# Gate products as four fp32 quarter-array matmuls, a new order of the first loads, and decayed keys on ScalarE

### What is the reference?

```python
def _rglru(xb, conv_buf, h0, pos0, conv_w, conv_b, w_r, b_r, w_i, b_i, lam):
    ...
    xg = conv.reshape(B, T, LRU_BLOCKS, LRU_BLOCK_W)          # 8 blocks of 64
    r = jax.nn.sigmoid(jnp.einsum('btnd,nde->btne', xg, w_r).reshape(B, T, W) + b_r)
    i = jax.nn.sigmoid(jnp.einsum('btnd,nde->btne', xg, w_i).reshape(B, T, W) + b_i)
    log_a = -LRU_C * r * jax.nn.softplus(-lam)
    a = jnp.exp(log_a)
    u = mult * i * conv                                       # mult from log_a
    _, h = lax.associative_scan(_lin_combine, (a, u), axis=1)

def _layer(x, ...):                                           # x is 1024 wide
    proj = rmsnorm(x) @ w_in                                  # 1024 x 4608
    qa, ka, va, ga, xb, gb, qc, kc, vc, gc = split(proj)
    oa = retention(qa, ka, va)        # state: sum over chunks of (decay * k)^T v
    ob = _rglru(xb, ...)
    oc = window_attention(qc, kc, vc)
    return x + concat[oa * silu(ga), ob * silu(gb), oc * silu(gc)] @ w_out
```

### What does the change do?

The gates: no cut into parts. The four 64x64 blocks of a job (two gates, two blocks) lie side by side in one 128x128 tile, each is one fp32 matmul of 64 rows by 64 columns, and each writes half of the partitions of a gate bank. The input gate's halves come out swapped, so ScalarE reads each half apart (one activation more per job) and writes it to the other half. The weights are 256 KB instead of 512 KB and are no longer a piece of the feed; `conv_cut` is gone, and with it two VectorE instructions per job.

The first pieces: the second part of the first weight unit comes before the chunk `x` of the previous block; half-step 0 does four steps of the own chunk, half-step 1 four steps of the previous one; the sample rows of that unit come one half-step later. The ring has seven buffers.

The retention: the decayed keys `k_dec` are written by ScalarE (four activations) instead of VectorE (one instruction), and the transposes and scores of the own keys, the chunk states and what hangs on them come one half-step later.

```diff
-SAMPLE_AT = {0: [(0, 0), (0, 1)], 1: [(0, 2)], 2: [(0, 3)]}
+SAMPLE_AT = {1: [(0, 0), (0, 1)], 2: [(0, 2)], 3: [(0, 3)]}
...
-FEED = [("x", OWN_X, 0, -1), ("w", 0, 0, -1), ("x", 0, 0, -1), ("w", 0, 1, 0), ("x", OWN_X, 1, 0), ("x", 0, 1, 0), ("w", 0, 2, 0),
+FEED = [("x", OWN_X, 0, -1), ("w", 0, 0, -1), ("w", 0, 1, -1), ("x", 0, 0, -1), ("x", OWN_X, 1, 0), ("x", 0, 1, 0), ("w", 0, 2, 0),
         ("w", 0, 3, 1)]
...
-    if _u == U["gB"]:
-        FEED += [("g", None, None, 24)]
...
-RING = 6
+RING = 7
...
             def main(hs):
+                if hs == 0:
+                    wait_cut(feed_index("x", OWN_X, 0))
+                    pe.wait_ge(S_["first_hi"], 1)
+                    pe.wait_ge(S_["first_lo"], 1)
+                    products(ob, 0, None, (0,))
+                    wait_cut(feed_index("w", 0, 0))
+                    products(ob, 0, None, (1,))
+                    wait_cut(feed_index("w", 0, 1))
+                    products(ob, 0, None, (2, 3)).then_inc(S_["hs_done"], 1)
+                    return
+                if hs == 1:
+                    wait_cut(feed_index("x", 0, 0))
+                    products(st, 0, 0, range(4)).then_inc(S_["hs_done"], 1)
+                    return
...
             def lru_gates(n):
-                pe.wait_ge(S_["cv_lo_set"], n + 1)
+                pe.wait_ge(S_["conv_set"], n + 1)
...
-                w, f = seg_len(n), JOBS[n][1]
-                hi, lo = (part[:, 0:w] for part in conv_parts(n))
-                for gate, bank in enumerate((g0, g1)):
-                    cols = slice(gate * P, (gate + 1) * P)
-                    mm = three_pass(bank[:, 0:w], wg_hi[:, f, cols], wg_lo[:, f, cols], hi, lo, True, True)
+                w, f, cv = seg_len(n), JOBS[n][1], job_rows(n)[0]
+                low, high = slice(0, HALF), slice(HALF, P)
+                for bank, rows, gate, out in ((g0, low, 0, low), (g1, low, 1, high), (g1, high, 1, low), (g0, high, 0, high)):
+                    mm = pe.matmul(bank[out, 0:w], wg[rows, f, gate, :], cv[rows, 0:w], start=True, stop=True, skip_group_check=True)
                 mm.then_inc(S_["gates_done"], 1)
...
-                if hs == 32:
+                if hs == 33:
                     pe.wait_ge(S_["k_own_set"], 1)
                     turn_heads("k_own", k_own)
...
-                i = (hs - HS_KV - 5) // 4
-                if hs % 4 == 3 and 0 <= i < NCH - 1:
+                i = (hs - HS_KV - 6) // 4
+                if hs % 4 == 0 and 0 <= i < NCH - 1:
                     chunk_state(i)
...
-                act.activation(i[:, 0:w], g1[:, 0:w], ACT.Tanh, bias=half_b[:, H + f:H + f + 1], scale=0.5).then_inc(
-                    S_["gates_read"], 1)
+                for out, rows in ((slice(0, HALF), slice(HALF, P)), (slice(HALF, P), slice(0, HALF))):
+                    act.activation(i[out, 0:w], g1[rows, 0:w], ACT.Tanh, bias=half_b[rows, H + f:H + f + 1], scale=0.5).then_inc(
+                        S_["gates_read"], 1)
...
+            def key_rows(i):          # ScalarE
+                main_done(("k", i))
...
+                for h in range(H):
+                    at = KV_CHUNKS[i] * H + h
+                    ins = act.activation(head(k_dec[:, i % 2, :], h), head(bank_of(("k", i)), h), ACT.Copy, scale=sck[:, at:at + 1])
...
-            def conv_cut(n):
-                cv, w, (hi, lo) = job_rows(n)[0], seg_len(n), conv_parts(n)
...
-                dve.tensor_copy(hi[:, 0:w], cv[:, 0:w]).then_inc(S_["cv_hi_set"], 1)
-                dve.wait_ge(S_["cv_hi_set"], n + 1)
-                dve.tensor_tensor(lo[:, 0:w], cv[:, 0:w], hi[:, 0:w].bitcast(F32), ALU.subtract).then_inc(S_["cv_lo_set"], 1)
...
-            def key_rows(i):          # VectorE
-                dve.tensor_tensor(heads(k_dec[:, i % 2, :]), heads(bank[:]), spread(sck[:, chunk * H:(chunk + 1) * H]),
-                                  ALU.mult).then_inc(S_["k_dec_set"], 1)
...
-    wg = np.zeros((P, H, 2, P), np.float32)
-    for n in range(8):
-        rows = slice(64 * (n % 2), 64 * (n % 2) + 64)
-        wg[rows, n // 2, 0, rows] = f["w_rgate"][0, n]
-        wg[rows, n // 2, 1, rows] = f["w_igate"][0, n]
+    wg = np.stack([f["w_rgate"][0], f["w_igate"][0]], axis=2).reshape(H, 2 * HALF, 2 * HALF).transpose(1, 0, 2)
```

More of the change, by code:

```diff
@@ L71, in last_use @@
     if u == U["kvC"]:
-        return p
+        return max(p, 1)
     if u == U["xb"]:
@@ L169 @@
 GATES_AT = (32, 33, 34, 35, 40, 41, 43, 44, 50, 51, 52, 53)
-CUT_AT = tuple(conv_at if n >= H else gates_at - 1 for n, (conv_at, gates_at) in enumerate(zip(CONV_AT, GATES_AT)))
 LATE_JOBS = (4, 5, 6, 7, 8, 9, 10, 11)
@@ L180 @@
 PAR = {"conv_w": 0, "conv_b": 16, "b_r": 20, "b_i": 24, "lam": 28, "sink": 32, "sink_s": 36}
+HALF = P // 2
 N_PAR = 37
@@ L206, in layer @@
         carry = sb("carry", [P, H])
-        wg_hi, wg_lo = (sb(name, [P, H, 2 * P], F32R) for name in ("wg_hi", "wg_lo"))
+        wg = sb("wg", [P, H, 2, HALF])
         mix_c_hi = sb("mix_c_hi", [P, H, P], F32R)
@@ L233, in layer @@
             jobs_tt = sb("jobs_tt", [P, H, SEG_MAX], scope=r)
-        with ExitStack() as r:
-            sb("under_tt", [P, 3 * SEG_MAX], scope=r)
-            jobs_tt_r = sb("jobs_tt_r", [P, H, SEG_MAX], F32R, scope=r)
         under = (3 + H) * SEG_MAX
@@ L295, in layer @@
             h_own = sb("h_own", [P, H, P + DS], scope=r)
[L296 to L299, removed]
         under += 2 * KD * GW
@@ L340, in job_rows @@
             return [t[:, f, :] for t in (inputs_of(seg), jobs_aa, roots_of(seg))]
-        def conv_parts(n):
-            seg, f = JOBS[n]
-            return [t[:, f, :] for t in (jobs_aa_r, jobs_cv_r if seg == 0 else jobs_tt_r)]
         pT, om_c = bias, qn
@@ L367, in layer @@
             tails_set s_fin_set y_done y_set ys_set stored_cache stored_kv stored_ret stored_tails stored_y
-            chain_v chain_a chain_p stat_set warm_set q_raw_set cv_hi_set cv_lo_set """.split()
+            chain_v chain_a chain_p stat_set warm_set q_raw_set wg_in """.split()
         S_ = {n: ctx.enter_context(nc.semaphore(n)) for n in names}
@@ L495, in source @@
                     return io["x_rows"][a]
-                if kind == "g":
-                    return io["w_gates"]
                 return io["w_units"][a, b] if kind == "w" else io["w_out"][a]
@@ L523, in _ @@
                 if (kind, a, b) == ("w", U["q"], 3):
+                    sp.dma_start(wg[:].rearrange("p h g n -> p (h g n)"), io["w_gates"]).then_inc(S_["wg_in"], 16)
                     for name in ("k", "v"):
@@ L597, in main @@
             def main(hs):
+                if hs == 0:
[12 more added lines that the diff above has]
+                    return
                 if hs < 4:
                     ks = (2 * hs, 2 * hs + 1)
[L600 to L605, removed]
+                    if hs == 2:
+                        wait_cut(feed_index("x", OWN_X, 1))
                     wait_cut(feed_index("w", 0, hs))
-                    products(ob, 0, None, ks if hs else ks[1:])
-                    if hs % 2 == 0:
-                        wait_cut(feed_index("x", 0, hs // 2))
+                    products(ob, 0, None, ks)
+                    if hs == 2:
+                        wait_cut(feed_index("x", 0, 1))
                     products(st, 0, 0, ks).then_inc(S_["hs_done"], 1)
@@ L715, in lru_gates @@
             def lru_gates(n):
-                pe.wait_ge(S_["cv_lo_set"], n + 1)
+                pe.wait_ge(S_["conv_set"], n + 1)
                 if n == 0:
-                    wait_cut(feed_index("g", None))
+                    pe.wait_ge(S_["wg_in"], 16)
                     pe.wait_ge(S_["om_c_set"], 1)
@@ L721, in lru_gates @@
                 else:
-                    pe.wait_ge(S_["gates_read"], 2 * n)
-                w, f = seg_len(n), JOBS[n][1]
-                hi, lo = (part[:, 0:w] for part in conv_parts(n))
-                for gate, bank in enumerate((g0, g1)):
-                    cols = slice(gate * P, (gate + 1) * P)
-                    mm = three_pass(bank[:, 0:w], wg_hi[:, f, cols], wg_lo[:, f, cols], hi, lo, True, True)
+                    pe.wait_ge(S_["gates_read"], 3 * n)
+                w, f, cv = seg_len(n), JOBS[n][1], job_rows(n)[0]
+                low, high = slice(0, HALF), slice(HALF, P)
+                for bank, rows, gate, out in ((g0, low, 0, low), (g1, low, 1, high), (g1, high, 1, low), (g0, high, 0, high)):
+                    mm = pe.matmul(bank[out, 0:w], wg[rows, f, gate, :], cv[rows, 0:w], start=True, stop=True, skip_group_check=True)
                 mm.then_inc(S_["gates_done"], 1)
@@ L838, in side @@
                     turn_one("gB_s", tok_s[:])
-                if hs == 32:
+                if hs == 33:
                     pe.wait_ge(S_["k_own_set"], 1)
                     turn_heads("k_own", k_own)
-                if hs == 33:
+                if hs == 34:
                     own_scores()
@@ L846, in side @@
                     turn_one("k_s", k_s[:])
```

(73 more changed lines are left out.)

### What did one profiled run look like?

The page is one execution under the profiler, slowest core; times in us unless marked ns, Lnnn a source line. Parts: engine busy times, 40 slices in busy tenths (PEclk is TensorE's granted clock), DMA queues, the critical chain, the costliest instruction groups (busy, mean ns, idle before and its releaser), DMA issues.

```text
span 268.7 us, 5025 instructions; the slowest of 8 cores (266.5 to 268.8 us)
## 1 busy us (share of the span) xinstructions
PE 260.8 (97%) x1954; PEld 217.9 (81%) x1954; DVE 184.0 (68%) x367; ACT 156.8 (58%) x273; POOL 34.9 (13%) x75
## 2 busy tenths in 40 slices
PE   7599999999999999999999999999999999999995
PEld 6377998998999898887788978887787878767975
DVE  0574586395858889985737479796299957894542
ACT  2487973593797077945469661656824565475400
POOL 1003387212101000040001011000000100000100
PEclk9679999999999999999999999999999999999999
DMA  5999999848918936679960002011120202088012
GB/s 151 314 311 304 323 304 305 291 146 249 314 39 254 290 112 201 235 199 173 313 245 0 0 2 78 0 35 45 39 78 4 78 1 78 5 231 306 32 58 79
DMA packets 13127, 41.81 MB, mean 156 GB/s; under 512 B 1840, under 2 KB 3136, under 8 KB 13104
## 3 DMA queue, kind: packets, MB, share of 16 engines
q1 hardware_dynamic: 11328, 38.71, 45.5%
q0 software_dynamic: 624, 1.84, 3.1%
q10 hardware_dynamic: 1152, 0.94, 1.0%
HBM read 39.90 MB, written 1.84 MB: 155 GB/s over the span
## 4 chain that ended last, share of the span: by engine, by line
PE 84%; DVE 9%; DMA 3%; ACT 2%; issue 1%; ACTq 0%; SPq 0%; DVEq 0%
PE product L542 16%; PE product L543 15%; PE product L544 15%; PE sample L593 5%; PE gate L542 4%; PE gate L544 3%; PE gate L543 3%; DVE jobs_cv L1310 3%; DMA raw<-in_w_units 3%; PE sample L882 2%; PE state L740 2%; PE state L542 2%; PE state L543 2%; PE state L544 2%; DVE jobs_tt L1355 1%; PE sample L542 1%
## 5 line engine op out<-in xcount | busy, mean ns | idle before, releaser
L1235 DVE SCALAR_TENSOR_TENSOR w<-raw,ng,w 128x512 fp32r<-128x512 f32 x72 | 49.3, 745 | 17.2 <-ACT w L968 17.2
L542 PE MATMUL product<-w,xr_hi 128*128 128x512 f32 x128 | 52.4, 409 | 0.0
L968 ACT ACTIVATE w<-raw,ng 128x512 fp32r<-128x512 f32 x72 | 46.1, 714 | 7.7 <-DMA raw<-in_w_units 5.9
L543 PE MATMUL product<-w,xr_hi 128*128 128x512 f32 x128 | 50.4, 394 | 0.0
L544 PE MATMUL product<-w,xr_lo 128*128 128x512 f32 x128 | 50.4, 394 | 0.0
L542 PE MATMUL product<-xr_hi,w 128*128 128x256 f32 (+1 forms) x112 | 32.7, 292 | 0.0
L543 PE MATMUL product<-xr_lo,w 128*128 128x256 f32 (+1 forms) x112 | 31.5, 281 | 0.0
L544 PE MATMUL product<-xr_hi,w 128*128 128x256 f32 (+1 forms) x112 | 31.4, 281 | 0.0
L542 PEld LDWEIGHTS product<-w,xr_hi 128*128 128x128 f32 x128 | 24.2, 189 | 6.5 <-issue 1.9
L544 PEld LDWEIGHTS product<-w,xr_lo 128*128 128x128 f32 x128 | 24.1, 188 | 5.7
L543 PEld LDWEIGHTS product<-w,xr_hi 128*128 128x128 f32 x128 | 24.1, 188 | 4.8 <-issue 0.2
(11 more groups left out here) (340 smaller groups left out, 539.5 us busy)
## 6 DMA issues: line engine op xcount, KB each, us to landing
raw<-in_w_units SPq DMA_DIRECT2D x36, 512.0 KB, 7.3
raw<-in_w_out SPq DMA_DIRECT2D x12, 512.0 KB, 4.8
raw<-in_x_T SPq DMA_DIRECT2D x11, 512.0 KB, 6.6
raw<-in_x_rows SPq DMA_DIRECT2D x5, 512.0 KB, 7.8
first_x<-in_x_T SPq DMA_DIRECT2D x2, 512.0 KB, 7.8
first_rows<-in_x_rows SPq DMA_DIRECT2D x2, 512.0 KB, 14.8
next_rows<-in_x_rows SPq DMA_DIRECT2D x1, 512.0 KB, 8.2
bias<-in_c_bias POOLq DMA_DIRECT2D x1, 512.0 KB, 6.3
```

The costliest lines, as they stand in the source:

```text
L542: pe.matmul(out, a_hi, b_hi, start=first, stop=False)
L543: pe.matmul(out, a_hi, b_lo, start=False, stop=False)
L968: ins = act.activation(w_part(a, 0)[:, k, :], src[:, kk * GW:(kk + 1) * GW], ACT.Copy, scale=ng[:, k:k + 1])
L1235: ins = dve.scalar_tensor_tensor(out=w_part(a, 1)[:, k, :], in0=src[:, kk * GW:(kk + 1) * GW], scalar=ng[:, k:k + 1], in1=w_part(a, 0)[:, ...
```

### How fast was the old version?

| what | value |
|---|---|
| time, median of 3 runs | 272.69 us (271.99 to 272.77) |
| time of the profiled execution | 271.71 us |
| span of the profiled core, first to last instruction | 268.7 us |
| TensorE busy | 260.8 us (97%) |
| VectorE busy | 184.0 us (68%) |
| ScalarE busy | 156.8 us (58%) |
| TensorE on the chain that ended last | 84% |
| mean share of DMA in 10 to 20 us and 30 to 50 us | 1.01 and 0.97 |
| mean granted clock of TensorE in 10 to 20 us | 0.83 |

### Did it help?

Faster: a run takes 0.64% less time than it did.

The changed kernel took 270.23 us against 272.16 us, medians of 11 runs each; the ratio is 0.9936, with a 95% interval of 0.9914 to 0.9959. It is faster by some 0.6%, or 1.7 us, where 4.5 us were forecast.

The account below looks back on a forecast made before the run. TensorE, busy 97% of the span, was taken to bound the kernel where the change acts. Start 2.0 - 0.5, gates 2.3 and turns 0.7 sum to 4.5 us less: 268.2 us predicted, range 265.8 to 271.4.

Parts of the forecast that it names:

- The start: First loads: with the second weight part ahead of the other chunk, the wait splits; 2.0 us less, 0.5 taken off for DMA.
- The products at half clock: Start of the kernel: about eight products after the longer weight wait run at half clock; part of this should go.
- The gates: Gate jobs: about 0.3 us saved for eight long jobs, 0.1 for four short ones; 2.8 in all, 2.3 counted.
- That the four quarters overlap: Gate matmuls: if the four quarters overlap, 384 columns cost about 0.63 us; otherwise a long job takes 2.5 us.
- The price of before, 1.13 us: Gate jobs before the change: a job of 384 columns takes 1.13 us, read from 150.13 to 151.26.
- the new price, 0.83: Gate job of 384 columns after: about 3 x 0.21 = 0.63 us and some 0.2 for changing type.
- That neither VectorE nor ScalarE bounds the half-steps: Half-steps: VectorE loses work and ScalarE gains some, but neither bounds them; nothing put down for that.
- The turns: Own keys: turned a half-step later, so TensorE's wait of 0.7 us for them goes.

### Why was the prediction right or wrong?

The direction was right, the size wrong: 4.5 us less were forecast and 1.7 measured. **The main cause of the gain is that TensorE waits less, at four places in the late part of the kernel, for work of VectorE or ScalarE.** With the gate jobs and the late side work changed and the start left as it was, the ratio was 0.9933, the same as the whole change's 0.9936. From the turn of the sample keys to the last matmul these two take 1.37 us off in the mean of the cores: 0.36 at the own keys (0.84 on the three cores that had waited 0.7 for them), 0.62 at one chunk state and 0.43 at two short gate jobs whose inputs VectorE had still been cutting. All else in this stretch, the other ten gate jobs included, adds up to no gain.

- **The start, 1.5 us forecast, nothing measured on the slowest core: this step failed.** The prediction said that with the second weight part loaded earlier the own chunk's steps could run while the other chunk lands, so that the wait is split and shrinks. It is split, but it does not shrink: the waits of the start take 3.2 us in the mean of the cores after and 2.8 before. On core 0 the second wait ends at 13.00 us instead of 14.64, but 42 products instead of 36 are then left to do before half-step 4, and three cores wait a third time near 18.5 us. Half-step 4, the first behind the start, begins at 25.55 us before and 25.40 after, in the mean of the cores. The products at half clock, which were to go, went on some cores and came on others: 7 to 12 on five of eight cores before, 6 and 13 on two after, and the slowest core after is the one with 13. What the prediction did not see at all is the ring of load buffers: with the sample rows a half-step later, buffers come back later. The new order alone, with six buffers, made the kernel slower (1.0045), and the whole change with six buffers instead of seven fell to 0.9984. The seventh buffer pays for the new order, and the two together bring the slowest core nothing.
- **The gates, 2.3 us forecast for their matmuls, next to nothing measured: the largest miss.** That the four quarters overlap was right: issuing them twice cost 0.64 us more for each long job, what one full fp32 matmul of 384 columns costs. The term was mis-sized at both ends. The price of before, 1.13 us, was read off a job behind fp32 work, where the first fp32r matmul costs more; among products a long job took 1.07 and a short one 0.72. And the new price, 0.83, left out that the first four quarters take 0.81 and not 0.64. With 0.09 for going into the quarters and 0.10 for coming out, a long job costs 1.00 and a short one 0.80, more than before. With the gates changed alone the ratio was 0.9967, but the eight long jobs together gave only 0.2 us of it; the larger part came from VectorE's cuts that went.
- **That neither VectorE nor ScalarE bounds the half-steps, so that nothing was put down for them: this step was wrong, and it hid what the change is worth.** VectorE's cuts stood in the path. The two cuts of the first gate job (0.28 and 0.56 us) ran just ahead of the own keys that TensorE waited for, and two short gate jobs waited for their own cuts: with the gates changed alone they went from 1.85 and 1.50 us to 1.26, from the product ahead to the second product behind. ScalarE's extra read of 0.58 us per job, in turn, made a chunk state wait 0.9 us for the value rows near 193 us, where it had been 0.4. Moving the chunk states a half-step later removed that wait.
- **The turns, 0.7 us forecast for turning the own keys a half-step later: the wait named there is gone, but the sum came near partly by luck.** The wait for the own keys was there on three of eight cores. It goes with the gates changed alone as well. With the keys, chunk states and decayed keys moved alone the ratio was 0.9982, its interval just including no change, and more of the mean gain came from the chunk state's wait, 0.62 us on all cores, which the prediction did not name.

### What carries over to other kernels?

Price a small group of matmuls from the last product ahead of it to the second product behind it, in its real neighbourhood: here the step into the quarters and the step back took back nearly all that their overlap saved, and the short jobs among products lost. An engine that is busy 58 or 68% of the span, as ScalarE and VectorE were here, can still be what TensorE waits for: the gain here came from moving or dropping such work, 1.4 us of it at four places. Count a wait with the slower start behind it: one listed as 0.4 us cost 0.62. When a read is moved later, look for the buffer that it frees: here, with the queue of loads busy, a half-step's delay cost 1.2 us of the whole time until a seventh buffer was added. And reordering the first loads moved the wait, but the work left behind it grew by as much.

### What did the runs show of the hardware?

- Behind a 128x512 fp32r product the first 64x64 quarter started at 0.32 us instead of 0.23, and so did fp32 work on 128x32 tiles of the array. Fp32 work on the whole array started at 0.23 (163.15 to 163.38 on core 0 of the kernel before), so going in it is not the type alone that costs. The first 128x512 fp32r product behind quarters, such tiles or whole-array matmuls of 128 columns took 0.31 to 0.35 instead of 0.23.
- Eight quarters of 64x64 by 384 columns took 1.45 us and four 0.81: some 0.17 us is paid once for the group. What it is for was not tried.
- An activation that reads 64 partitions of 384 columns took 0.58 us, as long as one that reads 128 partitions of them.
- In one and the same execution of the full change the granted clock at the start differed among the cores. Core 0 waited 2.97 us for its first weights and went on at full clock, 2.4 GHz (granted clock 1.00 from 9.5 to 16 us, no product over 0.6 us); core 6 waited 1.93 us and ran 13 products at or near half of it (granted clock 0.52 from 9.5 to 16 us, products 0.43 us apart), some 0.2 us more for each. So the length of that wait alone does not decide it; what does was not tried.
